# A decoder layer on 8 cores: weight halves stored in reverse and read with a step of -1

## The chip, the cores and the metric

The kernel runs on the 8 cores of one Trainium2 chip, two dies of four cores. Each core computes 128 of the 1024 token rows and reads all weights by itself; nothing is exchanged between cores. The metric is the device time in microseconds of the slowest core; the number before is the median of 3 runs.

## The reference

One layer of a decoder, width 1024, 1024 tokens, everything in float32. Cut to what matters here:

```python
def swiglu_ffn(h, w_gu, w_down):                 # w_gu 1024 x 5632, w_down 2816 x 1024
    gate, up = jnp.split(h @ w_gu, 2, axis=-1)
    return (jax.nn.silu(gate) * up) @ w_down

x = x + 0.5 * swiglu_ffn(rms_norm(x, ffn1_norm[l]), ffn1_w_gu[l], ffn1_w_down[l])
h = rms_norm(x, mix_norm[l])
q, k, v, c_pre, b_post, u, g_attn, g_conv = split_cols(h @ w_in[l], IN_WIDTHS)
attn = sliding_window_gqa(q, k, v, positions, rel_bias, sinks[l])
conv = b_post * short_conv(c_pre * u, conv_w[l])
merged = jax.nn.sigmoid(g_attn) * attn + jax.nn.sigmoid(g_conv) * conv
x = x + merged @ w_out[l]
x = x + memory_cross_attention(rms_norm(x, xattn_norm[l]), rms_norm(mem, mem_norm[l]),
                               xattn_wq[l], xattn_wkv[l], xattn_wo[l])
x = x + 0.5 * swiglu_ffn(rms_norm(x, ffn2_norm[l]), ffn2_w_gu[l], ffn2_w_down[l])
return rms_norm(x, final_norm)
```

## The kernel before

**Weights as a stream.** All weight matrices are cut by the host (`blocks_in_steps`, L1526) into blocks of 128 partitions x 1024 float32, 512 KB each, in the order of use. `moving` (L1528) makes the blocks of a matrix of 1024 x 512: two slices of 128 rows stand side by side in a block, each with its 512 output columns. A block of the down projection holds 128 rows with all 1024 columns, also used as two halves of 512. `still` (L1532) makes another kind: eight tiles of 128 x 128 side by side, for the keys of the memory ("mk") and for the convolution's inputs ("cu"). SyncE fetches the blocks in turn into the ring `raw` of 8 (three pairs at the end go to `ahead`, five are fetched by GpSimd).

**Splitting.** Every block except those of "cu" is split into a high and a low part of type float32r: ScalarE copies the block with rounding into part 0 of `wsp` (L867, in `keep`), and VectorE subtracts that from the block into part 1 (L1147). `wsp` has 6 slots. The first four blocks come and are split by halves (L908 and L1198). VectorE's signal `low_made` lets TensorE start on a block, and TensorE's `block_done` gives the slot back.

**Products.** `three` (L482) adds three products into one PSUM bank: high x high (L484), high x low (L485), low x high (L486). `three(o, lhs, rhs, ...)` has the tokens as the stationary operand and 512 columns of weights as the moving one wherever `rows` (L494) and `product` in `down` (L562) call it, with `parts` (L488) for the weights:

```python
def parts(n, a, b):
    return [wsp[:, slot(n), part, a:b] for part in range(2)]
```

`rows` serves the gate and up projections, all projections of the mixer, the output and cross-attention projections; `product` serves the down projection. `columns` (L513) is the other way round: weights stationary and 256 memory tokens moving. `scores` (L676) also calls `three`, with the attention's own keys `kz` as moving operand, and `conv_columns` (L520) reads blocks of `raw` as stationary tiles in plain float32.

**Order.** TensorE's program is written out by hand: first feed-forward network (11 chunks of 256 hidden columns, two token tiles, since the preceding 128 tokens are computed too), memory keys, the mixer with convolution and attention in slots, output projection, cross-attention, second feed-forward network (one token tile), final norm. Before the first product, TensorE runs 15 products of ones.

Of the kernel before, what the change touches and what calls it, by code (L numbers as in the profile page):

```python
# [14 lines left out]
P = 128  # L15
D, S, F, M = 1024, 1024, 2816, 256
HALF = 512
DT, MT = D // P, M // P
# [13 lines left out]
BLOCK = 1024  # L32
FC = 256
# [9 lines left out]
def stream():  # L43

    def ffn(n):
        for c in range(CHUNKS):
            yield ("gu", n, c), 4
            if c >= 2:
                yield ("down", n, c - 2), 2
        yield ("down", n, CHUNKS - 2), 2  # L50
        yield ("down", n, CHUNKS - 1), 2

    yield from ffn(0)
    for j in range(3):
        yield ("mk", j), 1
    yield ("kv",), 4
    for c in range(2):
        yield ("q", c), 4
    for i in range(DT):
        yield ("cu", i), 2  # L60
    for name in ("b0", "b1", "ga0", "gc0", "ga1", "gc1"):
        yield (name,), 4
    for j in range(3, 6):
        yield ("mk", j), 1
    for c in range(2):
        yield ("wo", c), 4
    for j in range(6, 8):
        yield ("mk", j), 1
    for c in range(2):
        yield ("xq", c), 4  # L70
    for c in range(2):
        yield ("mv", c), 4
    for c in range(2):
        yield ("xo", c), 4
    yield from ffn(1)
# [48 lines left out]
def block_at(step, b):  # L124

    if step in (("gu", 1, 0), ("gu", 1, 1)):
        return FIRST[("gu", 1, 0)] + OPENING[step[2]][b]
    return FIRST[step] + b
# [9 lines left out]
def hs(h):  # L138
    return slice(h * HALF, (h + 1) * HALF)
# [6 lines left out]
def build(nc, x, mem, memT, weights, consts, places, final_gain, out):  # L146
    with ExitStack() as ctx:
        def sb(name, shape, dt=F32):
            return ctx.enter_context(nc.sbuf_tensor(name, shape, dt))
# [4 lines left out]
        def overlay(*groups):  # L154

            size = lambda g: sum(int(np.prod(s[1:])) * (2 if d == BF16 else 4) for _, s, d in g)
            found, biggest = [], max(groups, key=size)
            for g in groups:
                if g is not biggest:
                    with ExitStack() as inner:  # L160
                        found += [inner.enter_context(nc.sbuf_tensor(*t)) for t in g]
            found += [ctx.enter_context(nc.sbuf_tensor(*t)) for t in biggest]
            byname = {t.name: t for t in found}
            return [byname[n] for g in groups for n, _, _ in g]
# [3 lines left out]
        wsp = sb("wsp", [P, SPLIT, 2, BLOCK], F32R)  # L168
# [134 lines left out]
        def lows(n):  # L303
            return low_made, SPLIT_NO[n] + 1

        def slot(n):
            return SPLIT_NO[n] % SPLIT
# [8 lines left out]
        def tiles_of(f):  # L316
            return (0, 1) if f == 0 else (1,)
# [5 lines left out]
        def chunk(f, c):  # L323
            return CHUNKS * f + c + 1
# [7 lines left out]
        def acc_bank(f, i, half):  # L332
            return bank[2 * i + half]
# [11 lines left out]
        def channel(norm, kt):  # L345
            return DT * norm + kt + 1
# [134 lines left out]
        def _(pe):  # L481
            def three(o, lhs, rhs, start, stop):  # L482

                pe.matmul(o, lhs[0], rhs[0], start=start, stop=False)  # L484
                pe.matmul(o, lhs[0], rhs[1], start=False, stop=False)  # L485
                return pe.matmul(o, lhs[1], rhs[0], start=False, stop=stop)  # L486

            def parts(n, a, b):  # L488
                return [wsp[:, slot(n), part, a:b] for part in range(2)]

            def both(src, kt, cols):
                return [src[:, part, kt, cols] for part in range(2)]

            def rows(step, blocks, outs, tokens, source, norm=None, in_the_middle=None):  # L494

                for b in blocks:
                    n = block_at(step, b)
                    if n >= HALVED:
                        pe.wait_ge(*lows(n))
                    for k in range(2):  # L500
                        kt = 2 * b + k
                        if n < HALVED:
                            pe.wait_ge(*((half_low, n + 1), lows(n))[k])
                        if norm is not None:
                            pe.wait_ge(h_low, channel(norm, kt))
                        for o, cols in zip(outs, tokens):
                            ins = three(o, both(source, kt, cols), parts(n, k * HALF, (k + 1) * HALF),
                                        kt == 0, kt == DT - 1)
                        if k == 0 and in_the_middle:
                            in_the_middle()  # L510
                    ins.then_inc(block_done, 1)
# [45 lines left out]
            def down(f, c):  # L557
                tiles = tiles_of(f)
                W = len(tiles) * P
                pe.wait_ge(actT_low, chunk(f, c))  # L560

                def product(k, half):  # L562
                    n = FIRST[("down", f, c)] + k
                    pe.wait_ge(*lows(n))
                    for i in range(len(tiles)):
                        ins = three(acc_bank(f, i, half),
                                    [actT[:, c % 2, part, k * W + i * P:k * W + (i + 1) * P] for part in range(2)],
                                    parts(n, half * HALF, (half + 1) * HALF), c == 0 and k == 0,
                                    c == CHUNKS - 1 and k == 1)
                    return ins  # L570

                if c < CHUNKS - 1:
                    for k in range(2):
                        product(k, 0)
                        product(k, 1).then_inc(block_done, 1)
                else:
                    product(0, 0)
                    product(1, 0).then_inc(half_summed, 1)
                    product(0, 1).then_inc(block_done, 1)
                    product(1, 1).then_inc(block_done, 1)  # L580
# [66 lines left out]
            for p in range(4):  # L647
# [4 lines left out]
                if p == 1:  # L652
                    pe.wait_ge(bias_made, 2 * BIAS_ROUNDS)
                    memory_keys(1)
            memory_keys(2)
            rows(("kv",), range(4), [bank[0], bank[1]], [tok(0), tok(1)], hT, norm=1)
            pe.wait_ge(mk_made, 2)
            spread(1, bank[7])
            rows(("q", 0), range(4), [bank[2]], [tok(1)], hT)
            pe.wait_ge(k_made, 2)  # L660
            for pr in range(2):
                for t in range(2):
                    ins = pe.transpose(bank[4][:, pr * KEYS + t * P:pr * KEYS + (t + 1) * P],
                                       ktok[:, t, pr * P:(pr + 1) * P], ident[:, :])
# [49 lines left out]
            for i in range(SLOTS):  # L714
# [29 lines left out]
                if i == CONV_TURN_SLOT:  # L744
                    pe.wait_ge(scored, PAIRS)
                    for e in range(2):
                        pe.wait_ge(conv_made, 4 * e + 4)
                        for k in range(4):
                            ins = pe.transpose(bank[e][:, k * P:(k + 1) * P], cv[:, 4 * e + k, :], ident[:, :])
# [757 lines left out]
def pair_head(j, g):  # L1507

    return 2 * (j // GROUP) * GROUP + g * GROUP + j % GROUP
# [16 lines left out]
def blocks_in_steps(w):  # L1526

    def moving(m):  # L1528

        return m.reshape(DT // 2, 2, P, HALF).transpose(0, 2, 1, 3).reshape(-1, P, BLOCK)  # L1530

    def still(m):  # L1532

        return m.reshape(DT, P, P).transpose(1, 0, 2).reshape(1, P, BLOCK)

    at = np.cumsum([0, D, KVH * HD, KVH * HD, D, D, D, D, D])
    q, k, v, c, b, u, ga, gc = (w["w_in"][0][:, at[n]:at[n + 1]] for n in range(8))
    order = np.concatenate([np.arange(HD) + HD * pair_head(j, g) for j in range(PAIRS) for g in range(2)])
    q = q[:, order]
    gates = {"b": b, "ga": ga, "gc": gc}  # L1540
    for step, _ in stream():
        name = step[0]
        if name == "gu":
            gu, n = w[f"ffn{step[1] + 1}_w_gu"][0], step[2] * FC
            yield moving(np.concatenate([gu[:, n:n + FC], gu[:, F + n:F + n + FC]], 1))
        elif name == "down":
            yield w[f"ffn{step[1] + 1}_w_down"][0][step[2] * FC:(step[2] + 1) * FC].reshape(2, P, BLOCK)
        elif name == "mk":
            yield still(w["xattn_wkv"][0][:, step[1] * P:(step[1] + 1) * P])
        elif name == "mv":  # L1550
            yield moving(w["xattn_wkv"][0][:, D:][:, hs(step[1])])
        elif name == "kv":
            yield moving(np.concatenate([k, v], 1))
        elif name == "q":
            yield moving(q[:, hs(step[1])])
        elif name == "cu":
            cols = slice(step[1] * P, (step[1] + 1) * P)
            yield np.concatenate([still(c[:, cols]), still(u[:, cols])], 0)
        elif name in GATES:
            yield moving(gates[name[:-1]][:, hs(int(name[-1]))])  # L1560
        else:
            yield moving(w[{"wo": "w_out", "xq": "xattn_wq", "xo": "xattn_wo"}[name]][0][:, hs(step[1])])
# [52 lines left out]
```

## Time and profile before

| | |
|---|---|
| median of 3 runs | 499.21 us (499.14 to 499.44) |
| the profiled execution | 499.24 us |
| its span, slowest core | 497.6 us (cores: 496.6 to 497.6) |
| TensorE busy | 485.5 us, 98% |
| VectorE, ScalarE, GpSimd busy | 363.4, 314.9 and 41.9 us |
| transfers, mean | 253 GB/s |
| TensorE's granted clock, by core | 0.996 to 0.999 |

The span runs from the first to the last instruction of a core. Busy time of TensorE is the union of its products, each of which is shown with its filling and draining; the spacing of their starts is what one costs in a row of them. "PE" is TensorE's product, "PEld" its load of a stationary operand, "DVE" VectorE, "ACT" ScalarE, "SPq" SyncE's queue; a group shows line, engine, operation, output and input, shapes, and after "x" the count. A granted clock of 1.00 is 2.4 GHz.

### The profile page before, as it was taken

Reading aid. Unit: us, or ns where it says so; the run is one execution under the profiler, and the core shown is the slowest. Engines: PE = TensorE matmul, PEld = TensorE weight load, DVE = VectorE, ACT = ScalarE, POOL = GpSimd, SP = SyncE. Lnnn points to the kernel's source line nnn. Section 1 sums busy time; section 2 is a strip of 40 time slices with the busy share of each in tenths; the row PEclk is TensorE's granted clock in tenths of the full one; section 3 lists DMA queues with packets and bytes.
Section 4 is the critical chain, followed back from the end, with each engine's and each line's share of the span. In section 5 each row is a group of like instructions: output and inputs, shape, how many; then the busy total and the mean of one; then the engine's idle time right before and its main releaser. Section 6 shows DMA issues by size and latency. Waiting matters only on the chain.

```text
span 497.6 us, 8222 instructions; the slowest of 8 cores (496.6 to 497.6 us)
## 1 busy us (share of the span) xinstructions
PE 485.5 (98%) x2528; PEld 412.8 (83%) x2528; DVE 363.4 (73%) x464; ACT 314.9 (63%) x453; POOL 41.9 (8%) x73
## 2 busy tenths in 40 slices
PE   7999999999999999999999999999999999999994
PEld 6778888888888888988999888988888878888883
DVE  3879675876978587655237978976934979998983
ACT  4685434447535443575448888758764889888873
POOL 0103210111010000111122001200001100000001
PEclk9999999999999999999999999999999999999999
DMA  7998996844864776548576998899899999998951
GB/s 212 334 341 242 302 310 230 272 124 163 262 163 163 209 203 195 166 141 269 189 237 218 303 336 282 280 339 311 251 332 344 335 317 319 291 283 259 324 202 44
DMA packets 34874, 125.66 MB, mean 253 GB/s; under 512 B 4176, under 2 KB 4304, under 8 KB 34448
## 3 DMA queue, kind: packets, MB, share of 16 engines
q1 hardware_dynamic: 31632, 114.57, 72.0%
q0 software_dynamic: 2912, 10.23, 7.3%
q8 instruction: 22, 0.36, 0.3%
q10 hardware_dynamic: 288, 0.34, 0.2%
q14 instruction: 20, 0.16, 0.1%
HBM read 124.53 MB, written 0.59 MB: 251 GB/s over the span
## 4 chain that ended last, share of the span: by engine, by line
PE 90%; DMA 3%; ACT 2%; DVE 2%; issue 2%; SPq 1%; ACTq 0%; DVEq 0%
PE bank L484 25%; PE bank L486 25%; PE bank L485 25%; PE bank L525 6%; DMA raw<-in_weights 3%; PE bank L553 2%; PE bank L710 1%; PE bank L590 1%; SPq L385 1%; DVE wsp L1147 1%; PE bank L608 1%; PE bank L815 1%; PE bank L696 1%; PE bank L796 1%; ACT wsp L867 1%
## 5 line engine op out<-in xcount | busy, mean ns | idle before, releaser
L867 ACT ACTIVATE wsp<-raw 128x1024 fp32r<-128x1024 f32 x188 | 196.2, 1060 | 94.2 <-PE bank L486 80.8
L1147 DVE TENSOR_TENSOR wsp<-raw,wsp 128x1024 fp32r<-128x1024 f32 x188 | 222.0, 1229 | 15.5 <-ACT wsp L867 14.3
L484 PE MATMUL bank<-wsp,hT 128*128 128x512 f32 x376 | 148.9, 396 | 3.7 <-DVE wsp L1198 1.8
L486 PE MATMUL bank<-wsp,hT 128*128 128x512 f32 x376 | 146.7, 390 | 0.0
L485 PE MATMUL bank<-wsp,hT 128*128 128x512 f32 x376 | 146.4, 389 | 0.0
L484 PEld LDWEIGHTS bank<-wsp,hT 128*128 128x128 f32 x376 | 70.7, 188 | 19.8 <-issue 6.0
L486 PEld LDWEIGHTS bank<-wsp,hT 128*128 128x128 f32 x376 | 70.6, 188 | 15.0
L485 PEld LDWEIGHTS bank<-wsp,hT 128*128 128x128 f32 x376 | 70.7, 188 | 13.7
L484 PE MATMUL bank<-wsp,actT 128*128 128x512 f32 x132 | 52.9, 401 | 0.0
L485 PE MATMUL bank<-wsp,actT 128*128 128x512 f32 x132 | 51.5, 390 | 0.0
L486 PE MATMUL bank<-wsp,actT 128*128 128x512 f32 x132 | 51.5, 390 | 0.0
L1308 DVE SCALAR_TENSOR_TENSOR act<-bank,rstd,sil 128x256 f32<-128x256 f32 x33 | 15.0, 479 | 20.8 <-ACT sil L931 20.4
L525 PE MATMUL bank<-hF,raw 128*128 128x130 f32 x256 | 30.1, 275 | 0.0
L525 PEld LDWEIGHTS bank<-hF,raw 128*128 128x128 f32 x256 | 29.4, 190 | 0.2
L486 PEld LDWEIGHTS bank<-wsp,actT 128*128 128x128 f32 x132 | 24.8, 188 | 5.3
L484 PEld LDWEIGHTS bank<-wsp,actT 128*128 128x128 f32 x132 | 24.8, 188 | 4.5
L485 PEld LDWEIGHTS bank<-wsp,actT 128*128 128x128 f32 x132 | 24.9, 188 | 4.5
L931 ACT ACTIVATE sil<-bank,rstd 128x256 f32<-128x256 f32 x33 | 14.4, 470 | 15.7 <-PE bank L486 15.7
L402 POOL DMA_DIRECT2D rep<-rel_dram x32 | 15.8, 499 | 82.5 <-DVE hot L1260 78.1
L1260 DVE SCALAR_TENSOR_TENSOR hot<-rep,held,inrange 128x1024 fp32r<-128x1024 bf16 x8 | 10.3, 1285 | 14.4 <-PE bank L590 14.3
L484 PE MATMUL bank<-memhT,wsp 128*128 128x256 f32 x64 | 18.5, 289 | 0.0
L486 PE MATMUL bank<-memhT,wsp 128*128 128x256 f32 x64 | 18.1, 283 | 0.0
(191 smaller groups left out, 540.4 us busy)
## 6 DMA issues: line engine op xcount, KB each, us to landing
raw<-in_weights SPq DMA_DIRECT2D x204, 512.0 KB, 7.1
begin<-in_weights SPq DMA_DIRECT2D x8, 384.0 KB, 9.2
ahead<-in_weights SPq DMA_DIRECT2D x3, 1024.0 KB, 12.3
rep<-rel_dram POOLq DMA_DIRECT2D x32, 64.0 KB, 5.3
xs<-in_x SPq DMA_DIRECT2D x1, 1024.0 KB, 17.6
begin<-in_mem POOLq DMA_DIRECT2D x1, 1024.0 KB, 11.0
begin<-in_memT POOLq DMA_DIRECT2D x1, 1024.0 KB, 16.1
ahead_bias<-in_weights POOLq DMA_DIRECT2D x1, 1024.0 KB, 12.4
```

The source lines that it names most:

```text
L385: sp.dma_start(first[:, kt, :], weights[kt * P * SLICE:(kt + 1) * P * SLICE].rearrange("(p n) -> p n", p=P)).then_inc(first_in[kt], 16)
L402: pool.dma_start(rep[32 * g:32 * g + 32, r % 2, :], bass.AP(rel_dram, (g * KEYS // 4 + r * KPR) * P, [[0, 32], [1, KPR * P]])).then_inc(re ...
L484: pe.matmul(o, lhs[0], rhs[0], start=start, stop=False)
L485: pe.matmul(o, lhs[0], rhs[1], start=False, stop=False)
L486: return pe.matmul(o, lhs[1], rhs[0], start=False, stop=stop)
L525: ins = pe.matmul(o[:, 0:CONV_TOK], come(block)[:, kt * P:(kt + 1) * P], hF[:, kt, :], start=kt == 0, stop=kt == DT - 1)
L553: ins = pe.transpose(turn_bank(f)[:, k * W + i * P:k * W + (i + 1) * P], act[:, c % 2, i, k * P:(k + 1) * P], ident[:, :])
L867: e.activation(wsp[:, slot(n), 0, :], come(n), ACT.Copy).then_inc(high_made, 1)
L931: e.activation(sil[:, c % 2, i, :], gu_bank(f, c, i)[:, 0:FC], ACT.Silu, scale=rstd[:, 3 if f else 0, t:t + 1]).then_inc(silu_done, 1)
L1147: e.tensor_tensor(wsp[:, slot(n), 1, :], come(n), wsp[:, slot(n), 0, :].bitcast(F32), ALU.subtract).then_inc(low_made, 1)
L1260: e.scalar_tensor_tensor(out=hot[:, :, :].rearrange("p k q -> p (k q)"), in0=rep[:, r % 2, :], scalar=lim[:, 1:2], in1=inrange[:, :], op0= ...
L1308: e.scalar_tensor_tensor(out=act[:, c % 2, i, :], in0=gu_bank(f, c, i)[:, FC:], scalar=rstd[:, 3 if f else 0, t:t + 1], in1=sil[:, c % 2, ...
```

## The change

The host writes each half of 512 columns of a moving block from the last column to the first: in `moving`, and in the branch for the down projection. On the chip a new helper `backward` takes the place of `parts` in `rows` and in `product`. It makes a view of the same half that begins at its last element and has a step of -1. The two reversals cancel: TensorE gets the columns in their old order, and PSUM holds the same. Blocks made by `still`, the reads in `columns` and `conv_columns`, `scores`, all transfers, splits, waits and the order of instructions on every engine stay as they are.

```diff
+            def backward(n, half):
+
+                last = half * HALF - 1
+                return [wsp[:, slot(n), part, last + HALF:last if half else None:-1] for part in range(2)]
+
@@ in rows
-                            ins = three(o, both(source, kt, cols), parts(n, k * HALF, (k + 1) * HALF),
+                            ins = three(o, both(source, kt, cols), backward(n, k),
                                         kt == 0, kt == DT - 1)
@@ in down, product
-                                    parts(n, half * HALF, (half + 1) * HALF), c == 0 and k == 0,
+                                    backward(n, half), c == 0 and k == 0,
                                     c == CHUNKS - 1 and k == 1)
@@ in blocks_in_steps
     def moving(m):
 
-        return m.reshape(DT // 2, 2, P, HALF).transpose(0, 2, 1, 3).reshape(-1, P, BLOCK)
+        return m.reshape(DT // 2, 2, P, HALF)[..., ::-1].transpose(0, 2, 1, 3).reshape(-1, P, BLOCK)
...
-            yield w[f"ffn{step[1] + 1}_w_down"][0][step[2] * FC:(step[2] + 1) * FC].reshape(2, P, BLOCK)
+            down = w[f"ffn{step[1] + 1}_w_down"][0][step[2] * FC:(step[2] + 1) * FC]
+            yield down.reshape(2, P, 2, HALF)[..., ::-1].reshape(2, P, BLOCK)
```

## Rows read from the trace of the kernel before

**Rows 1.** The page: busy us, share of the span, instructions of each engine.

```profile
PE 485.5 (98%) x2528; PEld 412.8 (83%) x2528; DVE 363.4 (73%) x464; ACT 314.9 (63%) x453; POOL 41.9 (8%) x73
```

**Rows 2.** The page: the chain that ended last, shares by engine and line.

```profile
PE 90%; DMA 3%; ACT 2%; DVE 2%; issue 2%; SPq 1%; ACTq 0%; DVEq 0%
PE bank L484 25%; PE bank L486 25%; PE bank L485 25%; PE bank L525 6%; DMA raw<-in_weights 3%; PE bank L553 2%; PE bank L710 1%; PE bank L590 1%; SPq L385 1%; DVE wsp L1147 1%; PE bank L608 1%; PE bank L815 1%; PE bank L696 1%; PE bank L796 1%; ACT wsp L867 1%
```

**Rows 3.** Waits of TensorE: us in total, times, longest us.

```profile
PE bank L484 <- DVE wsp L1198: 1.8, 2, 1.2
PE bank L484 <- DVE wsp L1147: 1.8, 2, 1.0
```

**Rows 4.** Windows: stretch, busy of PE, PEld, DVE, ACT, POOL, clock, DMA.

```profile
32.00:343.00 311.00, 311.00 (x1725) 269.90 (x1724) 224.54 (x289) 178.31 (x267) 34.70 (x57) 1.00 0.76 238
343.00:409.00 66.00, 64.20 (x309) 52.91 (x307) 43.85 (x60) 49.02 (x73) 3.41 (x5) 1.00 0.96 312
409.00:491.00 82.00, 81.86 (x372) 67.19 (x370) 73.80 (x80) 65.81 (x80) 0.18 (x1) 1.00 0.84 261
```

**Rows 5.** Groups of TensorE by form: line, operands, count, busy us, mean ns.

```profile
L484 PE MATMUL bank<-wsp,hT 128*128 128x512 f32 x376 | 148.9, 396 | 3.7 <-DVE wsp L1198 1.8 <-DVE wsp L1147 1.8
...
L485 PE MATMUL bank<-wsp,hT 128*128 128x512 f32 x376 | 146.4, 389 | 0.0
L484 PE MATMUL bank<-wsp,actT 128*128 128x512 f32 x132 | 52.9, 401 | 0.0
...
L484 PE MATMUL bank<-memhT,wsp 128*128 128x256 f32 x64 | 18.5, 289 | 0.0
...
L484 PE MATMUL bank<-wsp,memhT 128*128 128x512 f32 x32 | 12.9, 405 | 0.0
...
L484 PE MATMUL bank<-wsp,qT 128*128 128x512 f32 x16 | 6.2, 390 | 0.0
```

**Rows 6.** Timeline of TensorE near 200 us: start us, duration us, instruction.

```profile
199.70 0.39 PE L484 MATMUL bank<-wsp,actT 128*128 128x512 f32 x1
199.93 0.39 PE L485 MATMUL bank<-wsp,actT 128*128 128x512 f32 x1
...
202.42 0.28 PE L484 MATMUL bank<-memhT,wsp 128*128 128x256 f32 x1
...
203.85 0.28 PE L484 MATMUL bank<-memhT,wsp 128*128 128x256 f32 x1
```

**Rows 7.** Timeline of TensorE near 401 us.

```profile
401.19 0.39 PE L484 MATMUL bank<-wsp,hT 128*128 128x512 f32 x1
...
402.78 0.39 PE L485 MATMUL bank<-wsp,hT 128*128 128x512 f32 x1
```

**Rows 8.** The page: the two groups that split the blocks.

```profile
L867 ACT ACTIVATE wsp<-raw 128x1024 fp32r<-128x1024 f32 x188 | 196.2, 1060 | 94.2 <-PE bank L486 80.8
L1147 DVE TENSOR_TENSOR wsp<-raw,wsp 128x1024 fp32r<-128x1024 f32 x188 | 222.0, 1229 | 15.5 <-ACT wsp L867 14.3
```

**Rows 9.** The chain that ended last: start us, us; opening, then convolution.

```profile
6.35 13.29 DMA raw<-in_weights
...
31.82 0.63 PE bank L553 x4
32.44 0.23 PE bank L484
...
244.41 3.58 PE bank L525 x32
```

**Rows 10.** Groups of TensorE by form, in the first 32 us.

```profile
L484 PE MATMUL bank<-wsp,hT 128*128 128x512 f32 x32 | 12.9, 403 | 1.9 <-DVE wsp L1198 1.8
```

**Rows 11.** The chain that ended last, at its two stops between products.

```profile
347.26 1.24 DVE wsp L1147
...
404.86 1.74 ACT wsp L867 x2
```

## The prediction, before the kernel ran

> **What bounds the kernel now.** I read the page's engine line first [rows 1]: TensorE is busy for 485.5 of 497.6 us, VectorE and ScalarE for 363.4 and 314.9. A busy TensorE may still be a slow or a waiting one, so the chain that ended last comes next [rows 2]: 90% of it is TensorE, and three lines, L484, L485 and L486 (the three products of `three`), carry 25% each. The waits of TensorE for data are two of 1.8 us in all behind L1198 and two of 1.8 us behind L1147 [rows 3]. By stretch [rows 4] TensorE is busy for all 311.0 us from 32 to 343 us, for 64.2 of the next 66 and for 81.86 of the 82 after that, at a granted clock of 1.00, which is the 2.4 GHz level. The weight halves are made by ScalarE and VectorE with room to spare over most of this (178.3 and 224.5 of 311 us). The price of a product in `three` is therefore nearly the price of the kernel, and it is the thing that the change touches.
>
> How long is one product? The durations in the grouped lines (389 to 405 ns [rows 5]) hold the pipeline's filling and overlap each other. The spacing of starts is what counts. Twelve products of 512 columns start between 199.70 and 202.42 us [rows 6]: 2.72 / 12 = 226.7 ns each. Directly behind them stand products of 256 columns, 1.43 us for twelve (202.42 to 203.85): 119.2 ns. The difference, 107.5 ns for 256 columns, is **0.420 ns per column**, one column per clock at 2.4 GHz within the rounding of the rows. What is left, 226.7 - 512 x 0.420 = **11.7 ns, is paid once per product** whatever its width. The price is the same where transfers and splits are dense: seven products from 401.19 to 402.78 us, 227.1 ns each [rows 7].
>
> **The change part by part.** (1) The stored order. The host writes each half of 512 columns in reverse. Blocks keep their size and place in the stream, so each is the same 512 KB transfer; ScalarE's copy at L867 and VectorE's subtraction at L1147 pass over the same 128x1024 elements in the same order of addresses, 1060 and 1229 ns each [rows 8]. They work element by element, so only which value stands where differs. Cost: 0. These need no cover, because nothing is added.
>
> (2) The instructions. `backward` makes a view; it adds no instruction, semaphore or wait, and no step of any queue is moved. Cost: 0. If a longer encoding made the issue slower, TensorE's sequencer would have to fall behind a 227 ns product before anything was seen.
>
> (3) The read. The moving operand of every product made by `rows` and by `product` is now fetched from column 511 down to 0 of a half. How many are they? By the source operand the groups hold 376 with hT, 132 with actT, 32 with memhT and 16 with qT [rows 5], that is 556 calls of `three` and 1668 products. Not touched: the 192 products of the memory keys, where wsp is the stationary operand (memhT and wsp, x64 [rows 5]), the 24 with kz, the convolution's reads of raw at L525, and all transposes.
>
> How many of the 1668 are on the path? Up to 32 us the chain goes through the first transfers (13.29 us from 6.35) and ends in a transpose at 31.82, and from 32.44 us it is one product after another [rows 9]. In this opening 3 x 32 = 96 products run [rows 10]; they may hide a small cost behind transfers. The other 1572 run while TensorE is busy without a gap that matters, apart from a stop near 344 to 348 us (the norm's square root and the split at 347.26 [rows 11]) and one near 404 to 409 us [rows 11], which lie between products and are as long whatever a product costs. So one nanosecond more per product is 1.57 us. The smallest difference that a measurement of this kernel can tell from none, about 0.2% or 1.0 us, is 0.64 ns per product, a clock and a half.
>
> What does a step of -1 cost? No row of the trace shows a moving operand with a step other than 1, so it is bounded. From below: a change of the read cannot make columns go faster than one per clock, which they do already; it could only touch the 11.7 ns of fixed price, at best all of it, -11.7 x 1572 = -18.4 us. From above: nothing in the rows excludes that the fetch gives only half as many columns per clock, +215 ns per product. Between them the nearest rows are those of forward reads. I take **0**: values enter the array in the very order of before (the two reversals cancel), so the arithmetic, the results and their place in PSUM are unchanged, each half starts and ends on the same addresses as before, and each short aligned group of neighbours is still visited without leaving it. Only the direction of counting differs.
>
> The Trainium skill, page "SBUF — State Buffer", section "Door 1: The DMA port swizzle (why `[64,N]` ≈ `[32,N]`)", says that consecutive accesses to one 16-byte line run at full bandwidth and that two hits per line are enough. A backward walk over 4-byte elements hits each line four times, as the forward one does, so by this rule the sum is also 0; no row of this trace tests the rule backwards.
>
> The sum: 0 + 0 + 0. The profiled execution took 499.24 us, 497.6 of span and 1.6 around it, and agrees with the median of 499.21. Forecast: **499.2 us**. Nothing is late next, since nothing is taken away.
>
> **The rivals.** *The fetch loses column clocks* (slower). The forward read feeds 128 partitions with 4 bytes each 0.420 ns, and that may depend on neighbours in rising order being fetched together. If a backward read breaks the pairs, a product takes 512 x 0.420 = 215 ns more: 338 us on the path, 837 us, and up to 858 us with the opening's 96 products. If it loses only one column time for each group of four, it is 53.8 ns and 84.5 us: 584 us. It decides as soon as 0.0012 ns per column is lost. For it speaks that the forward rate is the highest this engine shows anywhere; against it, that the count is regular and every address aligned as before. Chance 12%. The same skill page, section "A bandwidth-pool intuition that's wrong (but worth ruling out)", lists the moving operand's path at about 614 GB/s for 2-byte elements. The trace shows 128 x 4 bytes in 0.420 ns, about 1219 GB/s, so a forward read goes at twice that; if the listed figure were what a backward read falls back to, the result would be the 837 us of this rival.
>
> *A fixed fee per product* (slower). The start of a backward read could cost something once. The fixed part in the rows differs by form: 11.7 ns here, and for the convolution 3.58 us for 32 records [rows 9], 111.9 ns for what I read as two passes of 130 columns (256 records stand for 16 blocks of 8 products), 260 x 0.420 = 109.2, so 2.7 ns. An added fee of 2.7 ns gives 4.2 us and 503.5; one of 11.7 ns gives 18.4 us and 517.6. It decides from 0.64 ns. No wait or overlap in the profile would swallow it after 32 us. Chance 10%, of which 6% up to 504.5 us.
>
> *The fixed price shrinks* (faster). If part of the 11.7 ns came from a meeting of the read with the forward writes of ScalarE and VectorE in the same memory, another order could avoid it: down to 480.8 us, from 0.64 ns on. Against it: the spacing is 226.7 ns near 200 us and 227.1 near 401 us [rows 6, 7], where the transfers and the two engines are busier [rows 4]. Chance 4%.
>
> *The change doesn't do what it says.* The view might be turned into a forward read by the build, with the same time as the forecast; it lies within the 74%.
>
> **How the numbers follow.** No difference: 74%, 499.2 within 0.2%. Fetch slower: 12%. Fixed fee: 10%. Shrunk price: 4%. Slower by over 0.2% is 12 + 10 = 22%, faster 4%, same 74%. The range takes the forecast's own band (498.4 to 500.2) and the light part of the fee: 74 + 6 = 80% from 498.4 to 504.5 us.
>
> **What the profile after would show.** If I am right: L484, L485 and L486 with hT at 389 to 396 ns, twelve products in 2.72 us, TensorE 485 us busy, the same two waits. If columns are lost: 512-column groups grow with their width, the products of the memory keys and the transposes stay, and ScalarE and VectorE idle more. If a fee is paid: the spacing grows by a constant and the same groups stay. The forecast is wrong if the 1668 products space wider or closer than 226.7 ns by over 0.64 ns while the 192 forward ones keep their 119.2.

## The result and the profile after

The changed kernel took **508.16 us** (507.64 to 510.27, 4 runs) against 499.32 us for the kernel before in the same call: a ratio of **1.0173, 95% interval 1.0149 to 1.0197**. That is 8.8 us slower, outside the range of 498.4 to 504.5. The first three kernels below (two of added series, and the one that stores in reverse and reads forward) ran at a lower mean granted clock, 0.85 to 0.95 by core, and so did the kernel before beside them, so only their stretches at a clock of 1.00 are used.

The page and the waits of the changed kernel, to be held against [rows 1 to 3]:

```profile
PE 494.5 (98%) x2528; PEld 413.5 (82%) x2528; DVE 363.0 (72%) x464; ACT 315.0 (62%) x453; POOL 41.5 (8%) x73
...
PE bank L484 26%; PE bank L486 26%; PE bank L485 26%; PE bank L530 6%; DMA raw<-in_weights 3%; PE bank L558 2%; PE bank L715 1%; PE bank L595 1%; SPq L385 1%; PE bank L820 1%; PE bank L701 1%; PE bank L801 1%; PE bank L613 1%; DVE wsp L1152 1%; ACT wsp L872 0%
```

```profile
PE bank L484 <- DVE wsp L1203: 2.6, 2, 1.8
...
PE bank L484 <- DVE wsp L1152: 0.7, 1, 0.7
```

TensorE is busy for 9.0 us more, the other engines for as long as before, and its waits are no longer. The span grew from 497.6 to 506.0 us. Where TensorE spends the 9 us is seen in its groups by form (line, operands, count, busy us, mean ns), against [rows 5]:

```profile
L484 PE MATMUL bank<-wsp,hT 128*128 128x512 f32 x376 | 151.5, 403 | 3.4 <-DVE wsp L1203 2.6 <-DVE wsp L1152 0.7
...
L485 PE MATMUL bank<-wsp,hT 128*128 128x512 f32 x376 | 149.4, 397 | 0.0
L484 PE MATMUL bank<-wsp,actT 128*128 128x512 f32 x132 | 53.9, 408 | 0.0
...
L484 PE MATMUL bank<-memhT,wsp 128*128 128x256 f32 x64 | 18.5, 289 | 0.0
...
L484 PE MATMUL bank<-wsp,memhT 128*128 128x512 f32 x32 | 13.2, 411 | 0.0
...
L484 PE MATMUL bank<-wsp,qT 128*128 128x512 f32 x16 | 6.4, 398 | 0.0
```

Every group whose moving operand is now read backward has a mean 6 to 8 ns longer. The group of the memory keys (memhT, wsp), whose moving operand is still read forward, has its 289 ns as before. The timeline near 205 us shows the spacing of starts, against [rows 6]:

```profile
202.72 0.40 PE L485 MATMUL bank<-wsp,actT 128*128 128x512 f32 x1
...
207.15 0.40 PE L486 MATMUL bank<-wsp,actT 128*128 128x512 f32 x1
207.38 0.28 PE L484 MATMUL bank<-memhT,wsp 128*128 128x256 f32 x1
...
208.82 0.28 PE L484 MATMUL bank<-memhT,wsp 128*128 128x256 f32 x1
```

Twenty backward products in 4.66 us are **233.0 ns each, against 226.7 ns**; twelve forward products of 256 columns in 1.44 us are 120.0 ns, against 119.2. I also added up the start-to-start times of neighbouring products of the four changed groups behind the first 27 us (those under 300 ns): 1503 of them with a mean of 228.0 ns before, 1506 with a mean of 233.8 ns after. The difference, 5.8 ns on about 1505, is **8.8 us**, the whole of the change.

So the question for the experiments was not where the time is but what about a backward read costs it.

### The profile page after: what moved, and what is told of

Its sections match the earlier page's. It is cut to its first block, busy times and chain, and to the rows that moved or that the text cites. A ratio compares the mean times of both kernels' runs of the same rounds, so it can differ in the third digit from the quotient of the medians.

```text
span 506.0 us, 8222 instructions; the slowest of 8 cores (504.6 to 506.0 us)
## 1 busy us (share of the span) xinstructions
PE 494.5 (98%) x2528; PEld 413.5 (82%) x2528; DVE 363.0 (72%) x464; ACT 315.0 (62%) x453; POOL 41.5 (8%) x73
## 4 chain that ended last, share of the span: by engine, by line
PE 91%; DMA 3%; DVE 1%; ACT 1%; issue 1%; SPq 1%; ACTq 0%; DVEq 0%
PE bank L484 26%; PE bank L486 26%; PE bank L485 26%; PE bank L530 6%; DMA raw<-in_weights 3%; PE bank L558 2%; PE bank L715 1%; PE bank L595 1%; SPq L385 1%; PE bank L820 1%; PE bank L701 1%; PE bank L801 1%; PE bank L613 1%; DVE wsp L1152 1%; ACT wsp L872 0%
## 5 line engine op out<-in xcount | busy, mean ns | idle before, releaser
L872 ACT ACTIVATE wsp<-raw 128x1024 fp32r<-128x1024 f32 x188 | 196.1, 1058 | 97.1 <-PE bank L486 89.3
L1152 DVE TENSOR_TENSOR wsp<-raw,wsp 128x1024 fp32r<-128x1024 f32 x188 | 221.9, 1228 | 14.5 <-ACT wsp L872 13.4
L484 PE MATMUL bank<-wsp,hT 128*128 128x512 f32 x376 | 151.5, 403 | 3.4 <-DVE wsp L1203 2.6
L486 PE MATMUL bank<-wsp,hT 128*128 128x512 f32 x376 | 149.4, 397 | 0.0
L485 PE MATMUL bank<-wsp,hT 128*128 128x512 f32 x376 | 149.4, 397 | 0.0
L486 PEld LDWEIGHTS bank<-wsp,hT 128*128 128x128 f32 x376 | 70.7, 188 | 17.0
L485 PEld LDWEIGHTS bank<-wsp,hT 128*128 128x128 f32 x376 | 70.8, 188 | 15.9
L484 PE MATMUL bank<-wsp,actT 128*128 128x512 f32 x132 | 53.9, 408 | 0.0
L486 PE MATMUL bank<-wsp,actT 128*128 128x512 f32 x132 | 52.5, 397 | 0.0
L485 PE MATMUL bank<-wsp,actT 128*128 128x512 f32 x132 | 52.4, 397 | 0.0
L486 PEld LDWEIGHTS bank<-wsp,actT 128*128 128x128 f32 x132 | 24.8, 188 | 6.0
L485 PEld LDWEIGHTS bank<-wsp,actT 128*128 128x128 f32 x132 | 24.9, 189 | 5.1
L486 PE MATMUL bank<-memhT,wsp 128*128 128x256 f32 x64 | 18.1, 283 | 0.0
```

The costliest lines, as they stand in the source:

```text
L872: e.activation(wsp[:, slot(n), 0, :], come(n), ACT.Copy).then_inc(high_made, 1)
L1152: e.tensor_tensor(wsp[:, slot(n), 1, :], come(n), wsp[:, slot(n), 0, :].bitcast(F32), ALU.subtract).then_inc(low_made, 1)
```

## The experiments

Six kernels only add short series behind the last product, when the tokens' result is waiting for its norm: 24 products each in a line of their own, for example

```diff
+            for n in N:
+                pe.matmul(bank[7][:, 0:HALF], T[n % 4], seen(511, -1, -1), start=True, stop=True)
```

with `T` four stationary tiles of hT and `seen(a, b, step)` columns of one slot of `wsp`. A series' price is its start subtracted from the start of the next one, divided by 24. It repeats to 0.4 ns. The granted clock was 1.00 throughout all series (a row of the windows shows it for the first kernel):

```profile
530.00:580.00 50.00, 50.00 (x216) 40.47 (x215) 2.40 (x6) 2.47 (x6) 1.28 (x1) 1.00 0.03 11
```

### First series: start, width, place, alternation, step

> The kernel before, with 18 series of 24 products each added behind the last product of the second feed-forward network (bank 7, stationary tiles of hT, moving columns of one wsp slot; their results are used by nobody). The spacing of starts of a series is the reading; the total is longer by about 95 us. Theory A, a fee at the start of a backward read: backward 512 columns about 6.3 ns over forward 512 (233.0 against 226.7), backward 384 and backward 256 columns each also about 6.3 ns over their forward twins, alternating directions half of it (3.2) on average, and backward reads that begin at column 512, 513, 514 or 515 cost what the one from 511 costs. Theory B, a loss per column: +0.0123 ns per column, so +4.7 ns at 384 and +3.2 ns at 256 columns. Theory C, the place of the first element within an aligned group of four: forward reads that begin at column 1, 2 or 3 cost up to 6.3 ns more than those from 0 and 4, and the backward read from 512 (first of a group) differs from that from 515 (last of a group). A step of 2 and of -2 over 1024 columns: under A the same 6.3 ns between the two, and no theory says what step 2 costs.

Timeline of TensorE in that kernel (start us, duration us, line, operands, count):

```profile
530.69 5.60 PE L864 MATMUL bank<-wsp,hT 128*128 128x512 f32 x24
536.13 5.77 PE L866 MATMUL bank<-wsp,hT 128*128 128x512 f32 x24
541.73 5.85 PE L868 MATMUL bank<-wsp,hT 128*128 128x512 f32 x24
...
586.77 3.03 PE L884 MATMUL bank<-wsp,hT 128*128 128x256 f32 x24
589.64 3.01 PE L886 MATMUL bank<-wsp,hT 128*128 128x256 f32 x24
592.48 4.33 PE L888 MATMUL bank<-wsp,hT 128*128 128x384 f32 x24
596.65 4.42 PE L890 MATMUL bank<-wsp,hT 128*128 128x384 f32 x24
600.91 5.84 PE L892 MATMUL bank<-wsp,hT 128*128 128x512 f32 x24
606.59 11.10 PE L894 MATMUL bank<-wsp,hT 128*128 128x512 f32 x24
617.51 11.38 PE L896 MATMUL bank<-wsp,hT 128*128 128x512 f32 x24
628.71 5.64 PE L898 MATMUL bank<-wsp,hT 128*128 128x512 f32 x24
```

Forward (L864) 5.44 / 24 = 226.7 ns, backward (L866) 233.3: the kernel's difference stands in isolation. But at 256 columns forward (L884) takes 119.6 and backward (L886) 118.3 ns; at 384, 173.8 and 177.5. A fee at the start of the read (theory A) would be the same at every width: it falls. Theory B, an even loss per column, would give 3.2 ns at 256, and there is none. The other places and orders fit none of the three:

| moving operand, 512 columns | ns per product |
|---|---|
| forward from column 1, 2, 3, 4 | 237.1, 233.3, 229.2, 231.3 |
| backward from column 512, 513, 514, 515 | 236.3, 236.7, 239.6, 233.3 |
| forward and backward in turn, same part (L892) | 236.7 |
| step 2 (L894), step -2 (L896) | 455, 467 |

A forward read from a place a few columns off costs as much as a backward one. Theory C (the place in a group of four) fails too, since column 4 is dearer than column 3.

### Second series: which of the two orders

> The kernel before, with 16 series of 24 products behind its last product, as in micro_a. Theory A (fee at the start of a read whose innermost step is -1, or of any negative step): 512 columns read in groups of 4 with the groups in reverse and the columns inside forward, and the same with the columns inside reversed and the groups forward, tell which step carries the fee; either costs 6.3 ns or 0. If every turn at a group's end cost something, groups of 4 would cost far more than groups of 64 and of 256. Backward 128 columns: +6.3 ns under A, +1.6 ns under B (a loss per column), unless the load of the stationary tile bounds both. Theory D, the fee comes from the load of the stationary tile meeting the backward read: with stationary tiles of 64 columns the difference of forward and backward falls below 6.3 ns; under A and B it stays 6.3. The same stationary tile each time, and a moving operand that walks over all slots and both parts: no change under A and B.

Three rows of its timeline: groups of four read downward with the columns inside upward (L868), then groups upward with the columns inside downward, a step of -1 (L870):

```profile
540.59 5.76 PE L868 MATMUL bank<-wsp,hT 128*128 128x512 f32 x24
546.18 5.63 PE L870 MATMUL bank<-wsp,hT 128*128 128x512 f32 x24
551.65 5.60 PE L872 MATMUL bank<-wsp,hT 128*128 128x512 f32 x24
```

L868 has **no negative step inside and costs 232.9; L870 has the step of -1 and costs 227.9**; there only the first three products, behind the dear series, are above 227 ns. Groups of 64 and of 256 read downward with the inside upward: 226.7 each. Two halves of 256, each read backward inside: 233.3. Backward over all slots and both parts 233.3, with one stationary tile 233.8: no matter. A stationary tile of 64 columns: 230.0 forward, 233.3 backward, so the difference does fall, as theory D said, but because the forward read gets dearer. At 128 columns the load of the tile seems to bound both (109.6 and 111.7 ns).

### Stored in reverse, read forward

```diff
-                            ins = three(o, both(source, kt, cols), backward(n, k),
+                            ins = three(o, both(source, kt, cols), parts(n, k * HALF, (k + 1) * HALF),
...
-                                    backward(n, half), c == 0 and k == 0,
+                                    parts(n, half * HALF, (half + 1) * HALF), c == 0 and k == 0,
```

> The weights stored in reverse as in the changed kernel, but read forward as before, so the products' columns are in the wrong order and the output is not the reference's. Every theory that puts the cost into the read (A, B, C, D): as the kernel before, ratio 1.000 within 0.2%, spacing 226.7 ns. The rival that the stored order costs something (other values in the arithmetic of the split or of the array, or another order of values on the bus): some or all of the 1.73%.

541.48 us against 541.34 us for the kernel before beside it; at those clocks such totals cannot tell 0.2%, so the spacing has to decide. In a stretch at a clock of 1.00 the timeline has 24 products in 5.44 us, 226.7 ns each:

```profile
208.04 0.39 PE L484 MATMUL bank<-wsp,actT 128*128 128x512 f32 x1
...
213.48 0.39 PE L484 MATMUL bank<-wsp,actT 128*128 128x512 f32 x1
```

Of the spacings of the four groups behind the first 27 us, 862 on core 0 of this run are 226 or 227 ns; in the changed kernel's profile none is, and 1461 are 233 or 234. The order in which the values are stored and split costs nothing in these stretches; the read carries the cost.

### The whole kernel with groups of four

Upward groups, step -1 inside (the host reverses each four):

```diff
-                last = half * HALF - 1
-                return [wsp[:, slot(n), part, last + HALF:last if half else None:-1] for part in range(2)]
+                return [wsp[:, slot(n), part, half * HALF:(half + 1) * HALF].rearrange("p (a b) -> p a b", b=4)[:, :, ::-1]
+                        for part in range(2)]
```

> Every moving half is stored with the four columns of each aligned group of four in reverse, the groups in rising order, and read as 128 groups upward with a step of -1 inside each group. So every read has the step of -1, but the groups of 16 bytes are visited upward. The added series showed 226.7 ns per product for this pattern (first micro series of this form) and 233.3 ns for its mirror. Theory E (what costs is going down from one short group to the next, the sign of the innermost step costs nothing): as the kernel before, 1.000 within 0.2%, 226.7 ns. Rival A (any step of -1 costs at the read's start): as the changed kernel, 1.0173, 233.3 ns.

Measured: ratio **0.9997, 0.9985 to 1.0009**. Its groups are those of the kernel before:

```profile
L485 PE MATMUL bank<-wsp,hT 128*128 128x512 f32 x376 | 146.4, 389 | 0.0
```

Its mirror has `[:, ::-1, :]` in that place (the host reverses the order of the fours):

> The mirror of the run with groups read upward: every moving half is stored with its 128 groups of four columns in reverse and the four inside each in their own order, and read with the groups downward and a step of +1 inside. Theory E (going down from group to group costs): as the changed kernel, 1.0173 (1.015 to 1.020), spacing 233.3 ns. Rival A (the sign of the innermost step costs): as the kernel before, 1.000.

Measured: ratio **1.0182, 1.0145 to 1.0219**; 12 products in 2.80 us, 233.3 ns each:

```profile
149.82 0.40 PE L484 MATMUL bank<-wsp,hT 128*128 128x512 f32 x1
...
152.62 0.40 PE L484 MATMUL bank<-wsp,hT 128*128 128x512 f32 x1
```

This pair decides the main question. Every changed read of the first kernel has a step of -1 and costs nothing; every one of the second has +1 inside and costs all of it. **What costs is to go down through the memory from one short group to the next, not the sign of the step.**

### The place of the stationary tile

> The kernel before with 16 series of 24 products behind its last one: the stationary tile begins at column 0, 2, 4, 8, 16, 32, 64 and 127 of its 256 token columns, and for each place the moving 512 columns are read once forward and once backward. Theory D (the fee is a meeting of the stationary tile's load with the moving read in the memory, so it depends on how the two lie to each other): the forward spacing, the backward one or their difference of 6.7 ns changes with the place, and one of the places may even be cheaper than 226.7 ns. Theory F (the fee belongs to the moving read alone): 226.7 forward and 233.3 backward at all eight places.

Forward and backward by the tile's first column, from the timeline:

| stationary tile from column | 0 | 2 | 4 | 8 | 16 | 32 | 64 |
|---|---|---|---|---|---|---|---|
| forward, ns | 226.7 | 231.3 | 233.3 | 232.9 | 233.8 | 232.5 | 227.1 |
| backward, ns | 233.3 | 233.3 | 233.8 | 233.3 | 233.3 | 237.1 | 233.3 |

```profile
513.50 5.76 PE L872 MATMUL bank<-wsp,hT 128*128 128x512 f32 x24
519.10 5.77 PE L874 MATMUL bank<-wsp,hT 128*128 128x512 f32 x24
```

Those two are the tile from column 4: a forward read costs 233.3 ns with nothing changed but the tile's place by 16 bytes. Theory F, that the fee belongs to the moving read alone, falls. The eighth place, column 127, took 227.1 forward and 233.4 backward. Twelve more places were read forward in a later kernel (L890 to L912 of the one with the short tiles below): column 60 took 226.7, 48 229.2, 6 230.8, 20 231.7, and 1, 3, 12, 24, 28, 40, 56 and 96 took 232.9 to 234.2. So the price does not simply rise with the distance from a multiple of 64 columns. The profile's own load of the tile lasts 188 ns on average at column 0 and 189 at column 4, so it is not a longer load that shows. I then moved hT in the whole kernel:

```diff
+        sb("shift", [P, 8])
         hT = sb("hT", [P, 2, DT, 2 * P], F32R)
+        sb("back", [P, 56])
```

> The kernel before, all reads forward, with the tensor hT (the stationary tokens of 1128 of the 1668 products) 32 bytes further on in the memory and every other tensor where it was relative to a grid of 256 bytes. Theory D (the price beside the columns comes from how the load of the next stationary tile and the running moving read lie to each other): the products with hT at 232.9 ns as in the added series at place 8, those with actT at 226.7; about 5.4 ns net on some 1030 products on the path, 5.6 us, ratio 1.011 (1.008 to 1.013). Theory F (the fee belongs to the moving read alone): 1.000.

Measured: ratio **1.0087, 1.0064 to 1.0109**. The products with hT got dearer, those with actT did not (L487 here is L485 of before: 389 and 390 ns there):

```profile
L487 PE MATMUL bank<-wsp,hT 128*128 128x512 f32 x376 | 148.5, 395 | 0.0
...
L487 PE MATMUL bank<-wsp,actT 128*128 128x512 f32 x132 | 51.5, 390 | 0.0
```

The control moves everything by the same 32 bytes, with the `shift` in front of `raw` and no `back`:

> The kernel before, all reads forward, with every tensor in the memory 32 bytes further on (where only hT was moved, the ratio was 1.0087). If it is the place of the stationary tile relative to the moving columns that counts, this is the kernel before: 1.000 within 0.2%, mean spacing of the products behind the opening 228.0 ns. If each operand's own place on a fixed grid counts, the products with hT and with the others are slower again: 1.009 or more.

Measured: ratio **0.9993, 0.9983 to 1.0002**, mean spacing 227.9 ns by the same sum as above (228.0 before, 231.9 with only hT moved). So at this distance it is the lie of the two operands to each other that counts.

### More places, widths and types

> The kernel before with 22 or so series behind its last product. Groups of 2, 8, 16 and 32 columns read with the groups downward and the columns inside upward: Theory E in its simple form (each step down from group to group costs a little) gives less as the groups get larger, from 233.3 ns with groups of 4 to 226.7 with groups of 64; a threshold gives 233.3 up to some size and 226.7 from the next. Groups of 8, 16, 32 with the groups upward and the columns inside downward: 226.7 if only the outer order counts, above it if going down inside a larger group costs. Forward reads that begin at column 8, 16, 32, 64, 256: Theory G (a read is cheapest from a place aligned to 16 or more columns, since from 1, 2, 3 and 4 it took 237.1, 233.3, 229.2 and 231.3 ns) gives 226.7 from 16 on; backward ones moved by the same amounts tell whether the 6.7 ns stay. Widths 448, 320 and 192: between the differences found at 256 (-1.2 ns or none), 384 (+3.9) and 512 (+6.7). Plain float32 products of 512 columns (four passes): fee times the number of reads, or hidden.

Groups of 2, 8, 16 and 32 read downward cost 233.3, 233.3, 233.8 and 232.1 ns, groups of 64 (above) 226.7. For the order of the groups that is a threshold between 32 and 64 columns, not a price per turn. Downward inside groups with the groups upward: 226.7 settled with groups of 4, then 232.9 with 8, **266.7 with 16** (L874) and 240.0 with 32 (L876). Forward from column 8, 16, 32, 64, 256: 232.9, 229.6, 232.1, 228.8, 226.7; "cheapest from a place aligned to 16" fails at 32. Backward from 519 and 527: 232.9 and 233.3. Widths 448, 320, 192: forward 202.9, 146.7, 110.8, backward 206.7, 146.7, 112.1. Plain float32 (two records per product, L908 forward and L910 backward): 20.62 us for 24, and the backward series has the same duration:

```profile
521.48 6.56 PE L874 MATMUL bank<-wsp,hT 128*128 128x512 f32 x24
527.88 5.92 PE L876 MATMUL bank<-wsp,hT 128*128 128x512 f32 x24
533.64 5.76 PE L878 MATMUL bank<-wsp,hT 128*128 128x512 f32 x24
...
605.86 20.78 PE L908 MATMUL bank<-wsp,hT 128*128 128x512 f32 x48
626.48 20.77 PE L910 MATMUL bank<-wsp,hT 128*128 128x512 f32 x48
```

At 859 ns per product of 512 columns, 1.68 ns for each, the order costs it nothing.

> The kernel before with 27 series of 24 products behind its last one. Stationary tiles of 32 and of 8 columns, forward and backward: Theory D says that forward and backward come together as the load gets short, since there is little left to meet; Theory F keeps 6.7 ns between them. A stationary tile with a step of 2: a longer load, other spacing under D. Three by three forward, backward, forward: 233.3 ns on average under theory H, 228.9 without it. Moving and stationary both moved by 4, 16 and 32 columns: 226.7 if only their lie to each other counts, 231 to 234 if the moving operand's own place counts too. actT as stationary tile, forward and backward: 226.7 and 233.3. Twelve more places of the stationary tile with the forward read: 226.7 at 96 and near 64, 231 to 234 between. 16-bit products of 512 columns in both directions: near 216 to 227, and no difference if the meeting needs 4-byte reads.

```profile
503.22 5.61 PE L868 MATMUL bank<-wsp,hT 128*8 128x512 f32 x24
508.67 5.77 PE L870 MATMUL bank<-wsp,hT 128*8 128x512 f32 x24
514.28 5.75 PE L872 MATMUL bank<-wsp,hT 128*128 128x512 f32 x24
...
525.48 5.78 PE L876 MATMUL bank<-wsp,hT 128*128 128x512 f32 x24
531.09 5.70 PE L878 MATMUL bank<-wsp,hT 128*128 128x512 f32 x24
...
631.10 5.35 PE L914 MATMUL bank<-wsp,hT 128*128 128x512 bf16 x24
636.29 5.34 PE L916 MATMUL bank<-wsp,hT 128*128 128x512 bf16 x24
```

A stationary tile of 8 columns leaves the difference where it was: 227.1 forward (L868), 233.8 backward (L870). Theory D expected the two to come together; in this form it falls. But 32 columns give 231.7 forward and 233.3 backward, 128 columns with a step of 2 give 232.9 and 233.8, and the load of the 8 columns still lasts 88 ns in the profile against 188, so how the load bears on the price stays open. Forward, backward, forward in turn from the same part (L876) took 233.8 ns on average, where each backward product paying for itself alone would have given 228.9: theory H, that a change of direction costs too, fits here. With 16-bit operands forward (L914) is 216.3 ns, backward lasts as long (5.35 and 5.34 us). Moving and stationary operand both moved by 16 and by 32 columns: 228.3 and 228.8 on average, and both settle at 226.7 within the series, while the tile alone at those places gave 233.8 and 232.5. Moved by 4, both: 230.8, so at 16 bytes the lie alone is not enough, though the whole kernel moved by 32 bytes had lost nothing. Nothing was cheaper than 226.7.

### One product of three backward

```diff
-                            ins = three(o, both(source, kt, cols), parts(n, k * HALF, (k + 1) * HALF),
+                            ins = three(o, both(source, kt, cols), mixed(n, k),
...
+            def mixed(n, half):
+                last = half * HALF - 1
+                return [wsp[:, slot(n), 0, half * HALF:(half + 1) * HALF],
+                        wsp[:, slot(n), 1, last + HALF:last if half else None:-1]]
```

> The kernel before with only the middle product of every three (L485, the low part of the weights) read backward from weights stored as before; its columns are in the wrong order, so the output is not the reference's. Theory H (a change of direction costs as well, as in the alternating series where the forward products took 233.3 and the backward ones 240.0 ns): forward after forward 226.7, backward after forward 240.0, forward after backward 233.3, 700 ns per three, the same as three backward ones, ratio 1.017 (1.015 to 1.019). A fee paid by each backward product alone: a third of 1.73%, ratio 1.006.

Measured: ratio **1.0045, 1.0023 to 1.0066**. Theory H would have given 1.017: for this kernel, whose high and low parts lie in two places, it falls. The lines show who pays:

```profile
L485 PE MATMUL bank<-wsp,hT 128*128 128x512 f32 x376 | 148.9, 396 | 0.0
...
L486 PE MATMUL bank<-wsp,hT 128*128 128x512 f32 x376 | 146.9, 391 | 0.0
```

L485, the backward one, has 396 instead of 389 ns, L486 behind it 391 instead of 390 [rows 5].

> The kernel before with 22 series of 24 products behind its last one. Forward from part 0 and backward from part 1, and the order of a call of three (forward high, backward low, forward high; the stationary tile high, high, low) answer why the run with L485 alone backward paid only a third: if a change of direction costs only where both reads are in the same part, the order of three gives about 229 ns on average (226.7 + 6.7 / 3), with all forward 226.7 and all backward 233.3. Widths 336 to 480 in both directions: a fee at the start would be the same at each; what was seen so far (none at 320, 4.4 at 384 and 448, 6.7 at 512 in the settled part) says that it grows with the width or jumps between 320 and 384. Backward with the stationary tile at places 24, 40, 48, 60 and 96: 233.3 or more everywhere if no place brings a backward read down to 226.7.

```profile
491.27 5.68 PE L864 MATMUL bank<-wsp,hT 128*128 128x512 f32 x24
496.79 5.66 PE L866 MATMUL bank<-wsp,hT 128*128 128x512 f32 x24
502.29 5.66 PE L868 MATMUL bank<-wsp,hT 128*128 128x512 f32 x24
507.78 5.60 PE L870 MATMUL bank<-wsp,hT 128*128 128x512 f32 x24
513.22 5.77 PE L872 MATMUL bank<-wsp,hT 128*128 128x512 f32 x24
518.82 3.86 PE L874 MATMUL bank<-wsp,hT 128*128 128x336 f32 x24
```

In the order of a call of three: one backward (L868) 228.8 ns, all forward (L870) 226.7, all backward (L872) 233.3. So each backward product pays its own 6.7 ns, a third of it on average, as in the whole kernel. Forward and backward in turn from two parts (L864): 230.0, where the same columns of one part gave 236.7. So a change of direction costs within one part and not between the two. Backward minus forward by width: -0.8 ns at 336, +2.5 at 352, +0.4 at 368, +2.1 at 400, +2.9 at 416, +2.5 at 480. It neither starts at a clean width nor grows evenly. Backward with the tile at 24, 40, 48 and 60: 233.3, 233.3, 233.8, 236.2. No place tried brings a backward read below 232.9.

No pattern was cheaper than the forward one at its place in the kernel before, so there was no faster version to run.

## Why the prediction was wrong

**What bounds the kernel: right.** The product's price is nearly the kernel's price; the 8.8 us lie in the spacing of the 1668 products and nowhere else, and no wait took up any of it.

**Parts (1) and (2), stored order and instructions, at 0: right.** The run that stores in reverse and reads forward is the kernel before.

**Part (3), the read, at 0: wrong. This is the step that failed.** I argued that each short aligned group of neighbours is visited without leaving it and only the direction of counting differs. The pair of runs with groups of four shows which half of that was false: turning round inside a group of four is free (0.9997), going down from group to group is not (1.0182). The backward read costs 6.7 ns per product when settled, 16 column times of 0.420 ns.

The rule of the Trainium skill, "SBUF — State Buffer", section "Door 1: The DMA port swizzle (why `[64,N]` ≈ `[32,N]`)", that two hits on a 16-byte line are enough for full bandwidth, did not hold for this read, and the measurement decides. The series with a step of 2 hits each line twice and took 455 instead of 227 ns; the descending one hits each line four times and took 233.3.

**The rival of a fixed fee, 10%: its time came, its cause did not.** Its bounds, 2.7 and 11.7 ns, hold the 5.8 ns, but they were taken from leftovers of forward products, and that the fee fell between them was luck. The fee is not at the start of a read: at 320 and 336 columns there is none. Only 4 of its 10% lay above 504.5 us, where the time fell. And it should have had more weight. Between a shift of 0.64 ns that shows and an unmeasured read pattern, 22% for "slower" was too little where the profile had 11.7 ns per product that I could not explain: an unexplained part of a price is a sign that something else than the columns may already limit it, and such a limit can move. Nor is that part the same at every width, as the prediction had it: forward products of 480 and 512 columns took 217.5 and 226.7 ns, 9.2 ns for 32 columns where 32 x 0.420 is 13.4.

**A size that was off: the price of a forward product.** It enters no term of the sum, but the sign of being wrong: I took the settled 226.7 ns for all. The mean before was 228.0, since after each stop or transpose it takes some products (232, 231 ns, then 227) to settle, while backward products are at 233 from nearly the first. 1572 x 6.7 would have been 10.5 us; 8.8 came.

**The other rivals fell.** No column clocks were lost in the way that one described (584 or 837 us). The fixed price did not shrink. And the change does what it says.

**What stays open.** How one finds the fee from addresses alone. Shown is that the float32r products have it and that none is seen in plain float32 or, to the 0.4 ns that a series resolves, with 16-bit operands; that it depends on the lie of the stationary tile to the moving columns; and that the order of groups matters up to 32 columns and no longer at 64. Not explained is why there is none at 256, 320 and 336 columns, why a tile from column 60 or 127 is as cheap as one from 0, and why a change of direction costs only within one part. That the two reads meet in parts of the memory that take turns is a guess: no run isolates it, and the tile of 8 columns speaks against the simple form of it.

## What to carry to other kernels

Where TensorE is the bound with float32r operands, keep the moving operand's addresses rising at fine scale. Free here were the columns reversed inside groups of four, and blocks of 64 or 256 taken in reverse order; reading all backward, or taking groups of 2 to 32 in reverse order, cost 2 to 3% of each 512-column product, and columns reversed inside groups of 16 cost 18%. Keep the stationary tile and the moving columns at the same place relative to a grid of 256 bytes: 32 bytes off for one tensor cost 0.87% of this kernel, moving all tensors together cost nothing. The grid is a rule of thumb from the places tried, with the exceptions named above. Before pricing an unseen access pattern at zero, divide the smallest visible difference by the count (here 0.64 ns) and ask which row bounds the price that tightly; if none does, most of the chance does not belong to "no change".

## What the runs showed of the hardware that was not expected

- A float32r product of 512 columns costs 226.7 ns settled and a 16-bit one 216.3 ns at the same clock. With the moving read or the tile a few columns off, the first rises to 229 to 237 ns, often to 233.3.
- A step of 2 on a float32r moving operand halves the column rate (455 ns), a step of -2 gives 467.
- Columns reversed inside groups of 16, groups upward: 266.7 ns, the dearest read with all columns adjacent; groups of 32: 240.0.
- After an interruption a forward stream needs a few products to settle at its price; a backward one is there at once.
- The same columns read forward and backward in turn cost 236.7 ns, more than either alone; forward from one part and backward from the other 230.0, their mean.
